# Down-projection: the output stores of a finished token block move from ScalarE's stream to SyncE's, ahead of a weight load

### What does this kernel compute?

```python
D_MODEL = 1024
D_FF = 11 * D_MODEL // 4          # 2816

def rmsnorm(x, g):
    xf = x.astype(jnp.float32)
    y = xf * lax.rsqrt(jnp.mean(xf * xf, axis=-1, keepdims=True) + EPS) * g.astype(jnp.float32)
    return y.astype(x.dtype)

def gated_conv_ffn(hn, buf, lp):
    g_pre, val = jnp.split(hn @ lp['w_ffn_up'], 2, axis=-1)
    g, buf_new = causal_dwconv(g_pre, buf, lp['ffn_conv_w'], lp['ffn_conv_b'])
    return (jax.nn.gelu(g) * val) @ lp['w_ffn_down'], buf_new
...
    f, ffn_new = gated_conv_ffn(rmsnorm(x, lp['norm_ffn']), ffn_buf, lp)
    x = x + f
...
    y_prompt = rmsnorm(xp, norm_final)[:, N_META:]
    y_sample = rmsnorm(xs, norm_final)
```

### Which lines change?

The four stores of a finished block (and, in the last block, the one of the sample rows) are issued by SyncE. For blocks 0 to 3 SyncE does so in the first pair of the next block, at c == 2, right before its load of weight half n + 4. For this the first two pairs of a block, which were a loop, are written out. ScalarE no longer issues these stores. For the last block ScalarE issues the stores of pieces 0 and 1, and SyncE those of pieces 2 and 3 and of the sample rows.

```diff
# SyncE
+            def final_store(j, parts):
+                yp = out["y_prompt"][0]
+                for m, (o, w) in parts:
+                    e.wait_ge(y_nm, 4 * j + m + 2)
+                    t = j * BW + o - NMETA
+                    lo = max(0, -t)
+                    hi = min(w, SEQ - t)
+                    e.dma_start(yp[t + lo:t + hi, :], YT[lo:hi, m]).then_inc(y_st, 16)
+                    if hi < w:
+                        e.dma_start(out["y_sample"][:, 0, :], YT[hi:hi + NS, m]).then_inc(y_st, 16)
...
-                def sync_pair(i, last=False, fills=((), (), (), ())):
+                def sync_pair(i, last=False, fills=((), (), (), ()), stores=False):
                     n, oc = 16 * j + 4 * i, 2 * i
                     ahead = not (last and j == NB - 1)
                     for c in range(4):
+                        if c == 2 and stores:
+                            final_store(j - 1, list(enumerate(rows_of)))
                         if c < 2:
                             fetch_down(n + c + 2, oc + 1, c)
                         elif ahead:
...
                 else:
-                    with e.Fori(0, 2) as i:
-                        sync_pair(i)
+                    sync_pair(0, stores=True)
+                    sync_pair(1)
                 sync_pair(2, False, FILLS[0])
                 sync_pair(3, True, FILLS[1])
+            final_store(NB - 1, list(enumerate(rows_of))[2:4])
# ScalarE
-                        if c == 2 and first and j:
-                            final_store(j - 1)
                         if c == 3:
                             if first and j:
                                 e.wait_ge(y_st, 64 * j)
...
             final_root(NB - 1)
-            final_store(NB - 1)
+            final_store(NB - 1, list(enumerate(rows_of))[0:2])
             e.wait_ge(y_st, 64 * NB + 16)
```

More of the change, by code:

```diff
@@ L781, in fetch_x2 @@
                 e.dma_start(YX[:, v], x2T[bass.ds(oc * P, P), cols(j)]).then_inc(yx_ld[v], 16)
+            def final_store(j, parts):
[8 more added lines that the diff above has]
+                        e.dma_start(out["y_sample"][:, 0, :], YT[hi:hi + NS, m]).then_inc(y_st, 16)
+            rows_of = [(m * P, w) for m, w in ((0, P), (1, P), (2, P), (3, TAIL))]
             fetch_inner(0, 0)
@@ L1524, in final_root @@
                     .then_inc(y_sq, 1)
[L1526 to L1535, removed]
             for q in range(3):
```

### What does the profiler show before the change?

One profiled execution on the slowest core, in us unless ns is written; L12 is line 12 of the kernel. 1 busy time (PEld: TensorE's weight loads), 2 busy tenths in 40 slices (PEclk: granted clock), 3 DMA queues, 4 the chain that ended last, 5 costly groups with the idle time before them and its releaser, 6 DMA issues.

```text
span 3229.8 us, 46435 instructions
## 1 busy us (share of the span) xinstructions
PE 2987.9 (93%) x15701; PEld 2606.4 (81%) x15701; DVE 1427.4 (44%) x1921; ACT 755.3 (23%) x1533; POOL 1205.8 (37%) x577
## 2 busy tenths in 40 slices
PE   4999999777798989988999999999999998999998
PEld 4899999643454545547999999999999998999998
DVE  5312444377665666615135444554455543212221
ACT  7000333322232323334011000000000003443442
POOL 1111111137765666605773222222222223454443
PEclk9999999877888989998999999999999999999999
DMA  7212332447776787544451111111111114555553
GB/s 224 74 66 91 108 114 100 117 112 244 239 224 206 231 259 237 186 128 162 136 184 60 45 43 52 52 41 45 46 52 46 47 53 167 197 181 175 186 196 108
DMA packets 249057, 422.72 MB, mean 131 GB/s; under 512 B 44693, under 2 KB 152418, under 8 KB 244370
## 3 DMA queue, kind: packets, MB, share of 16 engines
q1 hardware_dynamic: 167986, 322.58, 31.6%
q10 hardware_dynamic: 80616, 97.07, 9.0%
q0 software_dynamic: 288, 1.05, 0.1%
HBM read 337.21 MB, written 83.46 MB: 130 GB/s over the span
## 4 chain that ended last, share of the span: by engine, by line
PE 75%; SPq 5%; DVE 5%; issue 4%; DMA 4%; POOL 3%; ACT 3%; ACTq 0%; DVEq 0%; POOLq 0%
PE PS L2559 34%; PE PS L2224 14%; PE PS L2647 4%; PE PS L2649 4%; PE PS L2443 4%; PE PS L2648 4%; SPq L603 3%; SPq L596 2%; PE PS L2467 1%; DMA Vpg<-in_cache_v 1%; PE PS L2427 1%; PE PS L2352 1%; PE PS L2429 1%; DVE YT L2173 1%; DVE MP L1825 1%
## 5 line engine op out<-in xcount | busy, mean ns | idle before, releaser
L2559 PE MATMUL PS<-MH,VS 128*128 128x416 f32 (+1 forms) x4000 | 1080.4, 351 | 3.8 <-issue 2.2
L2559 PEld LDWEIGHTS PS<-MH,VS 128*128 128x128 f32 x4000 | 749.4, 188 | 14.1 <-issue 5.5
L2559 PE MATMUL PS<-ML,VS 128*128 128x416 f32 (+1 forms) x2000 | 699.8, 350 | 0.0
L2559 PEld LDWEIGHTS PS<-ML,VS 128*128 128x128 f32 x2000 | 376.0, 188 | 2.6 <-issue 0.8
L1071 POOL TENSOR_TENSOR DL<-DR,DH 128x1408 fp32r<-128x1408 f32 x80 | 258.5, 3231 | 286.3 <-ACT DH L1496 286.2
L924 POOL TENSOR_TENSOR prod<-Kpg,qb 128x1024 f32<-128x1024 f32 x118 | 279.4, 2367 | 167.5 <-DMA Kpg<-in_cache_k 81.1
L2443 PE MATMUL PS<-PT,VA 128*65 128x416 f32 (+16 forms) x816 | 335.2, 495 | 2.4 <-ACT PT L1359 1.8
L2647 PE MATMUL PS<-GH,DH 128*128 128x416 f32 (+1 forms) x880 | 315.0, 358 | 17.1 <-DVE GL L2155 8.9
L1000 POOL CAST VS<-VR 128x1024 fp32r<-128x1024 f32 x52 | 62.9, 1209 | 689.2 <-PE PS L2559 687.6
L2649 PE MATMUL PS<-GH,DL 128*128 128x416 f32 (+1 forms) x880 | 310.8, 353 | 0.0
L2648 PE MATMUL PS<-GL,DH 128*128 128x416 f32 (+1 forms) x880 | 309.2, 351 | 0.0
(11 more groups left out here) (286 smaller groups left out, 4313.4 us busy)
## 6 DMA issues: line engine op xcount, KB each, us to landing
Kpg<-in_cache_k SPq DMA_DIRECT2D x256, 256.0 KB, 4.6
Vpg<-in_cache_v SPq DMA_DIRECT2D x256, 256.0 KB, 4.2
DR<-in_w_down SPq DMA_DIRECT2D x80, 704.0 KB, 4.1
gT<-GO ACTq DMA_DIRECT2D x110, 208.0 KB, 1.9
VR<-in_w_up SPq DMA_DIRECT2D x44, 512.0 KB, 3.3
GRb<-gT SPq DMA_DIRECT2D x31, 416.0 KB, 5.0
WR<-in_w_stream SPq DMA_DIRECT2D x21, 512.0 KB, 3.4
GRa<-gT SPq DMA_DIRECT2D x24, 416.0 KB, 5.6
```

The lines of the kernel that those rows point to most:

```text
L2559: mm = e.matmul(PS[:, j, 0:full(j)], w[:, u, k], x[:, k, j * BW:j * BW + full(j)], start=(k == 0 and q == 0), stop=(k == KC - 1 and q == 2))
```

### How long did it take before?

| | |
|---|---|
| median of 3 runs | 3229.03 us (3224.3 to 3231.68) |
| profiled execution, own time | 3231.55 us |
| its span | 3229.8 us |
| mean granted clock of TensorE | 0.951 of full speed |
| TensorE matmul / weight load busy | 93% / 81% |
| VectorE / ScalarE / GpSimd busy | 44% / 23% / 37% |
| DMA over the span | 422.72 MB, mean 131 GB/s |
| down-projection | about 2684 to 3230 us of the span |
| matmuls L2647, L2648, L2649 | 880 each, 358 / 351 / 353 ns |

### Faster or slower?

Run time went up by 0.99%.

The changed kernel takes 3258.91 us (median; 3258.16 to 3260.99), the kernel before 3226.66 us beside it. The ratio is 1.0099, with a 95% interval of 1.0082 to 1.0117: 26 to 38 us slower.

What follows compares the result with a forecast made beforehand. TensorE was taken to bound the down-projection. A restart 6.6 us later, less about 0.4 us, over four block boundaries gave 4 x 6.2 = 25 us, with a few us of clock possible: 3254 us, 8 in 10 between 3242 and 3268.

Steps and rivals of the forecast that it cites:

- a weight load held back in SyncE's stream: Block boundaries: load issued at about 2817.7 instead of 2805.69, behind four stores; TensorE restarts 4.4 us later even at best.
- The other side: Down-projection: weight half not wanted until the stores are through, only ScalarE's relief counts, 3221 us; chance of faster 0.03.
- the stores ahead in the queue: SyncE's queue: 1.1 MB of stores ahead move the load's landing from 2821.7 at best to about 2824, restart 6.6 us later.
- The clock: TensorE: an idle gap this long may also cost some clock, a few us in all.
- The relief of ScalarE: Down-projection: taking the stores out of ScalarE's stream would alone return TensorE's 8.1 us of waits for GpSimd's low halves.
- a second short stall: Block boundaries: a further short TensorE stall goes away, taking about 0.4 us off the 6.6 us delay.
- The last block and the later loads: Last block's split stores change next to nothing, each waiting for its own piece; following loads slip but have slack.

### Why was the prediction right in its time, and where its steps missed?

**The main cause, a weight load held back in SyncE's stream: right.** The prediction said that the load of weight half n + 4, put behind the four stores, would be issued only when the last normalised piece is there, and that TensorE would then wait for it. That is what happened. Before the change the load was issued 3.4 us ahead of the start of the normalisation, after it 8.3 us behind (second block), 11.7 us later, and it took 1.6 us longer to land. TensorE ran out of work 11.4 us after the start of the normalisation in both kernels and needed the landing 4.8 us ahead of its next matmul, so 6.1 of these 13.3 us were slack and the gap became 7.2 us, from 1.7. Over four block boundaries TensorE's wait went from 8.1 to 26.9 us, and the kernel from 3226.66 to 3258.91 us. With the same four stores issued by the same engine but behind the next two weight loads, the loss vanished: 3233.62 us against 3229.92 for the kernel before, a ratio of 1.001 (0.9993 to 1.0027), and the down-projection, from its first to its last write of a chunk sum, took 506.5 us against 507.8. The other side, that the weight half would not be wanted until the stores are through (3221 us), did not occur: ScalarE stood 50.1 us in the stage waiting for weight loads, after 0.9 us before the change.

**What holds the load: the wait, hardly the bytes.** The prediction let the stores ahead in the queue push the landing to about 6.3 us after the load's issue. It was 5.6 us at the first boundary and 4.7 to 4.9 us at the other three. With the wait kept ahead of the load but the stores issued behind it, the average landing time was the same, 5.1 us, and the four gaps still summed to 25.4 us instead of 26.9; the 1.5 us match an issue 0.4 us earlier at each boundary. Both kernels have the stores beside the load; before the change, with no store beside it, it took 3.9 to 4.2 us, which leaves about 1 us per boundary for the stores (an estimate). This term was over-sized, by some 1.2 us per boundary, and the issue was put some 0.3 us too late: the prediction added 6.2 us of idle per boundary, 25 us in all, and the idle grew by 4.7 us per boundary, 18.8 us in all.

The Trainium skill, DMA: Bandwidth & Descriptors, Issuing engines are not separate DMA queues, says that transfers started by different engines run on the same 16 DMA engines and interleave, whichever engine started them. The traces agree: a 704 KB weight load issued by SyncE took 4.5 to 5.3 us to land among stores that ScalarE issued (the kernel before), and 4.7 to 5.6 us behind stores that SyncE issued itself. What differs from one issuing engine to another here is what its instruction stream waits for.

**The clock: named, but under-sized and left out of the sum.** The prediction named a cost in clock, "a few us in all", beside its 25 us and gave it no term. Behind each of the four gaps of 6.4 to 7.2 us the granted clock was 0.50, the 1.2 GHz level, for 15 or 16 matmuls, which then start 0.347 us apart instead of 0.188. Over the stage 63 such matmuls against 10 are 8.4 us. When TensorE was given 32 further matmuls in each gap, the clock stayed at 1.00 and the stage fell by 9.7 us with the weight no earlier. Idle and clock, 18.8 + 8.4 = 27.2 us, stand against 26.7 us measured for the stage; the forecast of 25 us came near it because two errors, 6 us too much idle and some 8 us of clock left out of the sum, offset each other. That offset was luck.

The Trainium skill, TensorE: Matmul & The Clock Gate, HAM oscillation — how this bites in real kernels, describes a loop in which every wait for data makes the next group of matmuls start at the half rate, so that the cost comes back with each wait. The trace of the changed kernel agrees for its waits of 6.4 to 7.2 us: the cost was paid at four boundaries of four.

**The relief of ScalarE, said to be worth 8.1 us alone: wrong.** The step took ScalarE's issue of the stores for the only thing that held its weight copies. With the stores moved away from ScalarE and no load delayed, TensorE still waited 9.2 us against 8.1, one weight half later, and the stage gained 1.3 us. ScalarE goes on to an 8.0 us wait until the stores have landed, because YT has one buffer, and its next weight copy is behind that wait. With that one copy put ahead of the wait as well, TensorE's waits for weights disappeared, the stage fell to 496.3 us and the kernel took 3216.83 us against 3228.11, a ratio of 0.9967 (0.9949 to 0.9986). The order of the stores and of the copy together are worth 11.5 us in the stage, the order of the stores alone 1.3 us. The error did not touch the forecast of 3254 us, whose sum takes only 0.4 us per boundary from it (a second short stall, which did go away); it bears on the other side, 3221 us.

**The last block and the later loads: right.** From the last chunk sum to the end it is 10.3 us before and 10.4 us after the split of the last stores, and the changed kernel has only four gaps, none at the later halves.

Of the 29.2 us between the two profiled spans, 26.7 lie in the stage and 2.4 ahead of it, where nothing was changed; the start of the stage varied by 13 us over seven profiles. The medians differ by 32.3 us. The 5.6 us above the stage's 26.7 are not traced to anything; a shift of that size lies within the variation of the start.

### What carries over to other kernels?

An engine that only issues transfers has a critical path too: what stands in its stream ahead of a load, above all a wait for a result, delays the load even if its queue is empty. Put a wait for a late result behind every load whose slack is smaller than the wait, and read the slack from the trace (here the load had 6.1 us to lose and landed 13.3 us later). Before counting on a relieved engine, follow its stream to the next wait: if one instruction further it waits for the same event, the stall only moves, and the dependent instruction has to move too. And price an idle gap of TensorE with the matmuls behind it at the low clock: here 2.5 us on top of each gap of 6 to 7 us.

### What was not expected of the hardware?

One thing is how the clock answered to the size of the gap. Four gaps of 1.9 to 2.4 us (all stores behind the loads) were followed by no slow matmul; in the kernel before, one of four stalls of 1.7 to 1.9 us was, by 10 of them:

```profile
3139.94 0.45 PE L2647 MATMUL PS<-GH,DH 128*128 128x408 f32 x1 [1.92 <-POOL DL L1071]
3140.23 0.36 PE L2648 MATMUL PS<-GL,DH 128*128 128x408 f32 x1
3140.41 0.52 PE L2649 MATMUL PS<-GH,DL 128*128 128x408 f32 x1
```

Behind gaps of 4.1 to 7.2 us (twelve, in three kernels) there was always a slow stretch, of 8 to 17 matmuls. Why the number varies within gaps of like size (8 behind 6.0 us in one kernel, 16 behind 6.4 in another) these runs do not settle.

The other is how much one engine's work slowed another's. A piece of VectorE's normalisation took 1.27 to 1.29 us by itself and 4.24 to 4.26 us while GpSimd did a subtraction of a weight half beside it, in the kernel before and with all stores behind the loads. In the last block, where no subtraction runs beside it, all four pieces are of the short kind. No run here took the subtraction away from one of the other blocks, so this is a coincidence seen each time and not a cause isolated.
